# Mixer of a decoder layer: a and b columns first, the low halves of the loop on VectorE, the first taps on ScalarE

**Profiler page.** One profiled execution on the slowest core, in us unless ns is written; L12 is line 12 of the kernel. 1 busy time (PEld: TensorE's weight loads), 2 busy tenths in 40 slices (PEclk: granted clock), 3 DMA queues, 4 the chain that ended last, 5 costly groups with the idle time before them and its releaser, 6 DMA issues.

```text
span 926.3 us, 14143 instructions
## 1 busy us (share of the span) xinstructions
PE 880.8 (95%) x5436; PEld 611.6 (66%) x5436; DVE 369.5 (40%) x724; ACT 314.7 (34%) x596; POOL 131.5 (14%) x62
## 2 busy tenths in 40 slices
PE   6999896999999899989999999999999999999994
PEld 6899896989999899875554545454545445454542
DVE  3699978536533333381221221222212321222225
ACT  4654553455555544352121212221222222121222
POOL 3444422003333344300000000000000000000000
PEclk9999997999999999999999999999999999999997
DMA  9855362049567865574899999999999999999951
GB/s 253 227 137 151 101 148 46 1 118 233 156 171 279 241 188 159 175 318 185 337 369 418 387 393 379 419 417 423 421 423 420 423 420 423 420 423 420 423 211 47
DMA packets 134287, 261.86 MB, mean 283 GB/s; under 512 B 14080, under 2 KB 106976, under 8 KB 109664
## 3 DMA queue, kind: packets, MB, share of 16 engines
q1 hardware_dynamic: 134240, 261.21, 76.7%
HBM read 259.74 MB, written 1.44 MB: 282 GB/s over the span
## 4 chain that ended last, share of the span: by engine, by line
PE 81%; DVE 12%; issue 2%; ACT 2%; SPq 1%; DMA 1%; DVEq 0%; ACTq 0%
PE bank L873 24%; PE bank L520 20%; PE bank L912 12%; PE bank L844 8%; PE bank L852 7%; DVE acc L1347 3%; PE bank L695 2%; DVE wlo L1309 1%; PE bank L700 1%; DVE nbk L1359 1%; DVE acc L1345 1%; PE bank L884 1%; PE bank L889 1%; PE bank L796 1%; PE bank L836 1%
## 5 line engine op out<-in xcount | busy, mean ns | idle before, releaser
L873 PE MATMUL bank<-ring,xg 128*64 128x512 f32 x1024 | 225.3, 592 | 0.0
L873 PEld LDWEIGHTS bank<-ring,xg 128*64 128x64 f32 x1024 | 74.4, 137 | 144.8 <-issue 144.7
L520 PE MATMUL bank<-xhi,whi 128*128 128x256 f32 x576 | 168.5, 292 | 0.4 <-ACT gtmp L1170 0.4
L520 PE MATMUL bank<-xlo,whi 128*128 128x256 f32 x576 | 164.4, 285 | 0.0
L520 PE MATMUL bank<-xhi,wlo 128*128 128x256 f32 x576 | 164.3, 285 | 0.0
L1264 POOL TENSOR_TENSOR wlo<-mixw,whi 128x1024 fp32r<-128x1024 f32 x50 | 122.9, 2458 | 245.3 <-ACT whi L978 245.3
L978 ACT ACTIVATE whi<-mixw 128x1024 fp32r<-128x1024 f32 x96 | 101.3, 1057 | 65.5 <-PE bank L520 63.0
L912 PE MATMUL bank<-ring,hidT 128*64 128x512 f32 x512 | 116.9, 598 | 1.3 <-issue 1.3
L1677 DVE SCALAR_TENSOR_TENSOR yr<-bank,wslot,yr 128x512 fp32r<-128x512 f32 x64 | 45.1, 746 | 169.0 <-ACT yr L1244 169.0
L520 PEld LDWEIGHTS bank<-xhi,whi 128*128 128x128 f32 x576 | 111.7, 194 | 0.8 <-ACT gtmp L1170 0.6
L520 PEld LDWEIGHTS bank<-xlo,whi 128*128 128x128 f32 x576 | 111.8, 194 | 0.2
(11 more groups left out here) (275 smaller groups left out, 936.6 us busy)
## 6 DMA issues: line engine op xcount, KB each, us to landing
ring<-in_w_gate_e SPq DMA_DIRECT2D x64, 1024.0 KB, 9.6
ring<-in_w_up_e SPq DMA_DIRECT2D x64, 1024.0 KB, 11.7
ring<-in_w_down_e SPq DMA_DIRECT2D x64, 1024.0 KB, 11.4
mixw<-in_w_in SPq DMA_DIRECT2D x72, 512.0 KB, 4.3
mixw<-in_w_branch_b SPq DMA_DIRECT2D x8, 512.0 KB, 3.9
mixw<-in_w_branch_a SPq DMA_DIRECT2D x8, 512.0 KB, 4.0
mixw<-in_w_out SPq DMA_DIRECT2D x8, 512.0 KB, 4.1
x_nat<-in_x SPq DMA_DIRECT2D x2, 512.0 KB, 4.3
```

Source lines behind the costliest of these rows:

```text
L520: last = mm(dst, left[l], right[r], start=start and n == 0, stop=stop and n == 2, skip_group_check=True)
L873: last = mm(bank[0][64 * a:64 * a + 64, :], tokens[:, k, 64 * a:64 * a + 64], ring[:, slot + 3 * a:slot + 3 * a + 2, k * FE:(k + 1) * FE], ...
```

**Timings so far.**

| what | value |
|---|---|
| time, median of 3 runs | 927.24 us (927.08 to 927.9) |
| the profiled execution: time, span | 928.07 us, 926.3 us |
| TensorE, VectorE, ScalarE, GpSimd busy | 95%, 40%, 34%, 14% of the span |
| TensorE busy from 60 to 80 us, VectorE busy | 19.23 us, 19.15 us |
| low half of a tile on GpSimd (L1264), on VectorE (L1309), mean | 2458 ns, 1293 ns |
| a first tap (L1345), the three others (L1347) of one tile | 0.47 us, 1.52 us |
| `N` complete (end of the last L1367) | 116.1 us |
| inversion of the 16x16 blocks on VectorE (L1414 to L1437) | 127.2 to 145.3 us |
| first matmul on `U` (L695) | 155.24 us |
| eight L433 issues (blocks out), from the first issue | 116.18 us, 3.78 us |

**Computes.**

```python
def token_mixer(x, w_in, conv_w, a_log, dt_bias, norm_w, w_branch_a, w_branch_b, w_out):
    proj = x @ w_in
    (q_a, k_a, v_a, q_b, k_b, v_b, z_b, a_b, b_b, gate_a, gate_b) = jnp.split(
        proj, np.cumsum(IN_SIZES)[:-1].tolist(), axis=-1)
    y_a = moba_attention(heads_a(q_a), heads_a(k_a), heads_a(v_a)).reshape(Bsz, S, MOBA_WIDTH)
    y_b = gated_delta_net(q_b, k_b, v_b, z_b, a_b, b_b, conv_w, a_log, dt_bias, norm_w)
    merged = jax.nn.sigmoid(gate_a) * (y_a @ w_branch_a) + jax.nn.sigmoid(gate_b) * (y_b @ w_branch_b)
    return merged @ w_out

def gated_delta_net(q, k, v, z, a, b, conv_w, a_log, dt_bias, norm_w):
    # causal convolution of width 4 on each channel, then silu
    qkv = jax.nn.silu(causal_depthwise_conv(jnp.concatenate([q, k, v], axis=-1), conv_w))
    ...
    qf = l2norm(qc.reshape(...)) * (DN_KEY_DIM ** -0.5)
    kf = l2norm(kc.reshape(...))
    beta = jax.nn.sigmoid(b)
    g = -jnp.exp(a_log) * jax.nn.softplus(a + dt_bias)
    o = chunk_gated_delta_rule(qf, kf, vf, g, beta)
    ...

def chunk_gated_delta_rule(q, k, v, g, beta):
    ...
    L = jnp.where(strict, jnp.einsum('bhnid,bhnjd->bhnij', kb, k) * decay, 0.0)
    T = lax.linalg.triangular_solve(L + eye, eye, left_side=True, lower=True, unit_diagonal=True)
    ...
```

**Patch.**

- The a and b columns (`w_ab`) are loaded before x and have their own semaphore; their halves are made before those of x. TensorE first does nine matmuls on `ones`, whose result isn't used. The transpose of the convolution's weights comes after the a and b projection.
- All low halves of tiles 4 to 35 are made by VectorE; before, GpSimd made two of three up to tile 27, and tiles 33 and 35.
- In the loop over heads 1 to 7 the first tap of each convolution is made by ScalarE (`tap`).
- The first `value_turn` comes after the k projection of head 1. The key products of the last head use banks 0 and 1 and don't wait for the products before them.
- The 16x16 blocks go out in two parts, heads 0 to 5 and heads 6 and 7, 16 transfers each, before eight in all.

```diff
--- before.py
+++ after.py
@@ -245,6 +245,7 @@
 
 
     x_in = [sem("x_left_in"), sem("x_right_in")]
+    wab_in = sem("wab_in")
     ident_in, early_in, late_in, vec_in, ln1_in = (sem("ident_in"), sem("early_in"), sem("late_in"), sem("vec_in"),
                                                    sem("ln1_in"))
     mix_in = [sem(f"mix_in{n}") for n in range(8)]
@@ -256,6 +257,7 @@
     gate_vec, gate_act = sem("gate_vec"), sem("gate_act")
     cum_done, wide_done, dist_done = sem("cum_done"), sem("wide_done"), sem("dist_done")
     proj_done = sem("proj_done")
+    tap_done = sem("tap_done")
     conv_step, conv_done, act_done = sem("conv_step"), sem("conv_done"), sem("act_done")
     v_turned, vb_done, vb_scaled, z_set = sem("v_turned"), sem("vb_done"), sem("vb_scaled"), sem("z_set")
     key_done, k_turned, ssq_set, kd_set = sem("key_done"), sem("k_turned"), sem("ssq_set"), sem("kd_set")
@@ -371,9 +373,7 @@
 
         if n < 4:
             return n % 2
-        if n < Z_TILES + 4:
-            return VEC if n % 3 == 1 else POOLE
-        return VEC if n < ATT_TILES else n % 2
+        return VEC if n < ATT_TILES + 4 else n % 2
 
     def low_count(n):
 
@@ -392,9 +392,9 @@
         first = CONST["levels"][0]
         x_v = x[0].rearrange("(t p) d -> p t d", p=P)
         sp.dma_start(const[:, 0:P], table[:, 0:P]).then_inc(ident_in, 16)
+        sp.dma_start(w_ab[:], w_in_v[:, :, COL["ab"]:COL["ab"] + 16]).then_inc(wab_in, 16)
         for n in range(2):
             sp.dma_start(x_nat[:, :, n * 512:(n + 1) * 512], x_v[:, :, n * 512:(n + 1) * 512]).then_inc(x_in[n], 16)
-        sp.dma_start(w_ab[:], w_in_v[:, :, COL["ab"]:COL["ab"] + 16]).then_inc(early_in, 16)
 
         def load(n):
             sp.dma_start(mix(n), tile_of(n)).then_inc(mix_in[n % 8], 16)
@@ -423,16 +423,22 @@
                 src = w[0, bass.ds(pair * 2 + n // 3, 1)].rearrange("a (p k) n -> p (a k n)", p=P)
                 sp.dma_start(ring[:, 6 * b + n], src).then_inc(exp_in[6 * b + n], 16)
 
+        def blocks_out(first, end):
+
+            sp.wait_ge(pair_set, 5 * end)
+            for r in range(8):
+                rows = slice(16 * r, 16 * r + 16)
+                for t in range(TT):
+                    sp.dma_start(n16[r, t * H + first:t * H + end].rearrange("h i j -> i h j"),
+                                 N[rows, t, first:end, rows]).then_inc(n16_out, 16)
+
         for n in range(8, NTILES):
             load_freed(n)
+            if n == Z_TILES + 8:
+                blocks_out(0, H - 2)
             if n == Z_TILES + 9:
-
-                sp.wait_ge(pair_set, 5 * H)
-                for r in range(8):
-                    rows = slice(16 * r, 16 * r + 16)
-                    sp.dma_start(n16[r].rearrange("m i j -> i m j"),
-                                 N[rows, :, :, rows].rearrange("i t h j -> i (t h) j")).then_inc(n16_out, 16)
-                sp.wait_ge(n16_out, 8 * 16)
+                blocks_out(H - 2, H)
+                sp.wait_ge(n16_out, 2 * 8 * TT * 16)
                 sp.dma_start(nblk[:], n16.rearrange("r m i j -> (r m) i j")).then_inc(n16_in, 16)
             if n == ATT_TILES + 7:
 
@@ -530,6 +536,9 @@
                              kc == 0, kc == KC - 1)
             last.then_inc(proj_done, 1)
 
+        pe.wait_ge(const_set, 1)
+        for n in range(9):
+            mm(bank[7][:, 0:P], ones[:], ones[:], start=True, stop=True)
         pe.wait_ge(ident_in, 16)
         for b in range(4):
             if b % 2 == 0:
@@ -538,8 +547,6 @@
                 k, t = 2 * b + n // 2, n % 2
                 last = tr(bank[b][:, n * P:(n + 1) * P], x_nat[:, t, k * P:(k + 1) * P], ident)
             last.then_inc(x_turned, 1)
-        pe.wait_ge(early_in, 48)
-        tr(bank[4][:, 0:96], conv_rows[:], ident[0:96, 0:96]).then_inc(x_turned, 1)
 
         pe.wait_ge(wab_lo_set, 1)
         for k in range(KC):
@@ -548,6 +555,8 @@
             last = three(bank[5][:, 0:T], (wab[:, 0, k], wab[:, 1, k]), (xhi[:, k], xlo[:, k]), k == 0, k == KC - 1)
         last.then_inc(ab_done, 1)
 
+        pe.wait_ge(early_in, 32)
+        tr(bank[4][:, 0:96], conv_rows[:], ident[0:96, 0:96]).then_inc(x_turned, 1)
         project("vb", 0, bank[0])
         pe.wait_ge(ab_set, 1)
         for t in range(TT):
@@ -580,27 +589,31 @@
 
         def key_products(h):
 
+            last_head = h == H - 1
             pe.wait_ge(act_done, 3 * h + 3)
             pe.wait_ge(dist_done, 18)
-            if h > 0:
+            if h > 0 and not last_head:
                 pe.wait_ge(pair_set, 5 * h)
             for t in range(TT):
                 tokens = slice(t * P, (t + 1) * P)
-                last = mm(bank[3][:, t * 2 * P:(t + 1) * 2 * P], qk[:, 1, h, tokens], qk[:, :, h, tokens],
+                last = mm(bank[0 if last_head else 3][:, t * 2 * P:(t + 1) * 2 * P], qk[:, 1, h, tokens], qk[:, :, h, tokens],
                           start=True, stop=True)
             last.then_inc(key_done, 1)
-            if h > 0:
+            if h > 0 and not last_head:
                 pe.wait_ge(kd_set, h)
             for t in range(TT):
-                last = tr(bank[4][:, t * P:(t + 1) * P], qk[:, 1, h, t * P:(t + 1) * P], ident)
+                last = tr(bank[1 if last_head else 4][:, t * P:(t + 1) * P], qk[:, 1, h, t * P:(t + 1) * P], ident)
             last.then_inc(k_turned, 1)
 
         for h in range(1, H):
             pe.wait_ge(conv_done, 3 * h - 2)
             project("vb", h, bank[0])
-            value_turn(h - 1)
+            if h > 1:
+                value_turn(h - 1)
             pe.wait_ge(conv_done, 3 * h - 1)
             project("kb", h, bank[1])
+            if h == 1:
+                value_turn(h - 1)
             key_products(h - 1)
             pe.wait_ge(conv_done, 3 * h)
             project("qb", h, bank[2])
@@ -642,6 +655,9 @@
 
             if h > 0:
                 pe.wait_ge(qk_set, h * 2)
+            else:
+                pe.wait_ge(pair_set, 5 * H)
+                pe.wait_ge(kd_set, H)
             project("qa", h, bank[0])
             if h == 1:
                 for n in range(4):
@@ -658,14 +674,10 @@
             pe.wait_ge(qk_set, h * 2 + 2)
             if h > 0:
                 pe.wait_ge(att_vec, ATT_VEC * (h - 1) + 1)
-            else:
-                pe.wait_ge(kd_set, H)
             mm(bank[4][:, 0:P], qkT[:, 0, 0:P], qkT[:, 1, 0:P], start=True, stop=True)
             mm(bank[4][:, P:3 * P], qkT[:, 0, P:T], qkT[:, 1, :], start=True, stop=True).then_inc(score_done, 1)
             if h > 0:
                 pe.wait_ge(ga_set, h)
-            else:
-                pe.wait_ge(pair_set, 5 * H)
             project("ga", h, bank[3])
             pe.wait_ge(vT_set, h + 1)
             if h == 0:
@@ -960,13 +972,12 @@
         A = nc.scalar.activation
         act.sem_inc(hidT_set, 1)
         nc.scalar.preload_act_table_set("natural_log_exp_and_others")
+        act.wait_ge(wab_clear, 2)
+        act.wait_ge(wab_in, 16)
+        A(wab[:, 0, :, 0:16], w_ab[:], ACT.Copy).then_inc(wab_hi_set, 1)
         for b in range(4):
             act.wait_ge(x_turned, b + 1)
             A(xhi[:, 2 * b:2 * b + 2].rearrange("p k t -> p (k t)"), bank[b][:], ACT.Copy).then_inc(xhi_set, 1)
-            if b == 0:
-                act.wait_ge(wab_clear, 2)
-                act.wait_ge(early_in, 48)
-                A(wab[:, 0, :, 0:16], w_ab[:], ACT.Copy).then_inc(wab_hi_set, 1)
 
         def split(n):
 
@@ -978,6 +989,13 @@
             A(whi[:, n % 4].rearrange("p k c -> p (k c)"), mix(n).rearrange("p k c -> p (k c)"),
               ACT.Copy).then_inc(whi_set, 1)
 
+        def tap(k, h):
+
+            act.wait_ge(proj_done, 3 * h + k + 1)
+            act.wait_ge(act_done, 3 * h - 2 + k)
+            channel = (16, 8, 0)[k] + 72 + h
+            A(acc[:, k], bank[k][:, 0:T], ACT.Copy, scale=conv_w[:, channel:channel + 1]).then_inc(tap_done, 1)
+
         def silu(k, h):
 
             act.wait_ge(conv_done, 3 * h + k + 1)
@@ -995,10 +1013,11 @@
             act.wait_ge(k_turned, h + 1)
             if h > 0:
                 act.wait_ge(ssq_set, TT * h)
+            turned = bank[1 if h == H - 1 else 4]
             for t in range(TT):
-                A(spare[:, t * P:(t + 1) * P], bank[4][:, t * P:(t + 1) * P], ACT.Square,
+                A(spare[:, t * P:(t + 1) * P], turned[:, t * P:(t + 1) * P], ACT.Square,
                   accum_out=ssq[:, t, h:h + 1]).then_inc(ssq_set, 1)
-            A(kd0[:, h], bank[4][:, 0:P], ACT.Copy, scale=e_last[:, h:h + 1]).then_inc(kd_set, 1)
+            A(kd0[:, h], turned[:, 0:P], ACT.Copy, scale=e_last[:, h:h + 1]).then_inc(kd_set, 1)
 
         split(0)
         split(1)
@@ -1033,12 +1052,15 @@
         split(6)
         silu(2, 0)
         for h in range(1, H):
+            tap(0, h)
             split(3 * h + 4)
             silu(0, h)
             values(h - 1)
+            tap(1, h)
             split(3 * h + 5)
             silu(1, h)
             keys(h - 1)
```

(31 more changed lines are left out.)

**Forecast.** It took VectorE's order to pace the loop before, TensorE after, and the 16x16 blocks' way to end the stage. 927.2 - 2 - 3 - 4 - 2.5 - 4 - 0.5 = 911.2; predicted 911.5 us, range 906 to 919.

**Effect.** The edit saved 0.82% of the run time.

The changed kernel takes 919.51 us (median of 4 runs, 918.49 to 919.97) against 927.16 us before: the ratio is 0.9918, with a 95% interval of 0.9898 to 0.9938. So it is faster by 7.65 us, half of what was forecast. The profiled execution has a span of 917.9 us (926.3 before).

What follows compares the result with a forecast made beforehand.

Steps and rivals of the forecast that it cites:

- VectorE sets the pace of the loop and stands behind GpSimd once per head: Loop over heads: VectorE's order sets the pace; `nbk` takes 2.42 us behind GpSimd's low half, a head 10.93 us.
- A head will cost 10.0 to 10.2 us, TensorE being the limit, 4 us less over six heads: Loop over heads: VectorE drops to 9.6 to 9.9 us, TensorE needs about 9.95 us and becomes the limit.
- The start gains 2 us: Ahead of the loop: the a and b path no longer waits for the convolution's weights, 2 us less.
- The first turned value gains 3 us: TensorE's 2.0 us wait for the first turned value and the half clock after it go, 3 us.
- The last key products gain 2.5 us: Last head: TensorE's key products no longer wait 2.5 us.
- So `N` is complete about 11.5 us earlier: End of the loop: with the savings at start, turned value, loop and last key products, `N` is complete 11.5 us earlier.
- Sixteen short transfers cost as much as eight longer ones: Sending the 16x16 blocks: sixteen transfers for the last two heads cost as much as eight before, so nothing is won.
- The inversion gains 4 us: Inversion: three VectorE operations behind GpSimd (3.33, 3.27 and 1.75 us) come free, 4 us less.
- `U` arrives about 15 us earlier: After the inversion: `U`, for which TensorE waited 7.6 us, arrives about 15 us earlier.
- TensorE still waits 2 us ahead of `U`: Ahead of `U`: TensorE waits about 2 us, as the last two low halves are made behind the inversion.

**Why the prediction was half right.**

**The main cause.** The kernel is 7.65 us faster (919.51 against 927.16) because VectorE, on whose chain the 16x16 blocks and through them the inverse hang, stands behind GpSimd in fewer places. Two places carry it. In the inversion of the 16x16 blocks the operations that took 3.33, 3.27 and 1.75 us are free, and it takes 13.1 us and not 17.7; with the low halves of two attention tiles alone given back to GpSimd it took 17.2 us again and the kernel 921.81 us. In the loop over heads a head takes 10.31 us and not 10.63 on average; there the relief must pay for two more low halves of 1.13 us, and does so only together with the first taps on ScalarE: with the low halves alone back on GpSimd a head took 10.99 us (922.95 us in all), with the taps alone back on VectorE 10.96 us (924.06 us). One of the two low halves costs nothing while the taps are on ScalarE, as VectorE would wait for a tap in that time: 1.62 us with the low halves on GpSimd, 0.49 in the changed kernel. Against this the sending of the blocks in two parts costs 3.4 to 4 us: with it alone undone the blocks were there 3.4 us sooner after `N` was complete, and the kernel took 915.53 us. With the two parts the blocks land no earlier than before, at 123.7 us in both kernels. VectorE begins with them 3.8 us earlier all the same, because before they lay ready until 127.55 us, while VectorE was still at the work ahead of them.

The Trainium skill, SBUF — State Buffer, section "SBUF: two separate sides", says that VectorE and GpSimd share a port pair which the one that starts first keeps for the whole instruction. By the same section a VectorE operation with two inputs in SBUF is shut out only by a GpSimd operation that reads SBUF. The trace agrees in both: before the change `nbk` ended at 58.49 us and GpSimd's low half at 58.46, and while GpSimd filled `U` with zeros (111.77 us, 1.81 us long), which reads nothing, a low half on VectorE took its usual 1.23 us.

Point by point:

- *VectorE sets the pace of the loop and stands behind GpSimd once per head.* Right for the kernel before, and the hold came back when the low halves alone went back to GpSimd.
- *A head will cost 10.0 to 10.2 us, TensorE being the limit, 4 us less over six heads.* The size was off: 10.31 us, and 1.95 us less over six heads. The forecast took 10.93 us for every head, but two of the six took 10.2 and 9.9 us before, as the operation that stood behind GpSimd there took 1.67 and 1.47 us and not 2.4. And the limit isn't TensorE, which itself waits 0.15 us per head for VectorE, but the way from VectorE to ScalarE and back: a tap stands behind silu and the scaled values, or the squares of the keys, in ScalarE's order, so that VectorE waits 0.23 and 0.49 us per head for it.
- *The start gains 2 us.* 0.5 us: `g_wide` begins at 21.33 us and not at 21.81. The a and b products were ready in time, but in VectorE's order their copy stands behind the low half of tile 2, whose high half comes hardly earlier than before (at 14.50 us and not at 14.98, right behind the load), and the next operation, `g_u`, then took 2.41 us behind GpSimd's low half of tile 3 (0.94 us before).
- *The first turned value gains 3 us.* No gain from moving it is seen: with the turn put back alone the kernel took 919.68 us and `N` was complete 0.4 us earlier. But TensorE then waited 0.38 us for it and not 2.0, so what the wait had cost before stays open; in the trace VectorE enters the loop only 0.3 us earlier.
- *The last key products gain 2.5 us.* About 1 us: with the old banks alone `N` was complete 0.9 us later and the kernel took 921.0 us. VectorE had a low half to make in that time.
- *So `N` is complete about 11.5 us earlier.* This is the step that failed most: it was 4.4 us. Three terms of that sum were waits and half clock of TensorE, and `N` is made by VectorE, from work that TensorE for the most part had ready in time. What counts is what shortens the chain through VectorE and ScalarE: 0.3 us at the entry, 1.95 us in the loop, 1.1 us by the banks, and 1.1 us because one `qd` no longer stood behind GpSimd (1.41 us, now 0.28).
- *Sixteen short transfers cost as much as eight longer ones.* Wrong: one takes 0.42 us on SyncE's queue where it carries two heads and 0.45 us where it carries eight, so sixteen take 8.36 us (one of them 1.24) and eight 3.78. This took back all of the 4.4 us: the blocks landed at 123.7 us as before. What the forecast had not seen offsets it: that the blocks had lain ready for 3.9 us before.
- *The inversion gains 4 us.* Right: 4.6 us.
- *`U` arrives about 15 us earlier.* It lies ready 7.6 us earlier (147.5 us and not 155.1).
- *TensorE still waits 2 us ahead of `U`.* 4.0 us. The inversion ended 8.4 us earlier, the first matmul on `U` started 6.35 us earlier. Behind the inversion VectorE now makes two low halves (4.55 us with the hold by GpSimd), masks `AT` and does the first attention head's steps; ScalarE's exponential waits for these, and ScalarE's copy for the matmuls' bank stands behind it. So 1.4 of the 4.0 us are spent with `U` ready. This is read from the trace; no run took the two low halves away from there.

The direction was right, and the hold by GpSimd was rightly seen. That the time lies only half a microsecond outside the range is in part luck: `N` came 7 us later than the sum had it, and the 3.8 us at the start of the inversion came from a slack that the sum did not hold. The sum was filled with savings of the wrong engine.

**What to carry to other kernels.**

Before a wait of an engine is added to a saving, look at what ends the stage and walk back from there: a saving counts only if that chain passes through it. A small operation with the length of another engine's large one is held, and freeing it counts in full on the chain, but the work that is moved to free it has to go on top, here two low halves, of which one fits into a wait for ScalarE that the moved taps made. Where data arrives for an engine, see whether it is used at once or lies ready, before an earlier arrival is added to a saving. When a transfer is split to start earlier, count the issues of the part that stays on the path: the last part should have fewer, not as many again.

**What the runs showed of the hardware.**

- The issue time of a small transfer hardly depends on its size: 0.42 us for 16 rows of 2 pieces of 64 bytes, 0.45 us for 16 rows of 16 such pieces, one issue every 0.47 and 0.49 us (one of sixteen took 1.24 us). From issue to landing it was 1.86 us for the last of the blocks and 2.03 us for `nblk` (2.5 in the kernel before). The Trainium skill, DMA: Bandwidth & Descriptors, section "Anatomy of one DMA — SWDGE (gpsimd) path", puts a fixed cost of about 2 us on a transfer issued by GpSimd, most of it the confirmation of the last write. These two, issued by SyncE, are near that figure.
- Which operation of VectorE is held moves with small shifts in time: `nbk` (2.42 us) before, `rk` (1.99 us) with the low halves back on GpSimd and the taps on ScalarE. In two of the seven heads before it was `qd` (1.47 and 1.41 us, 0.28 when free) and in one `rk` (1.67 us).
- The half clock comes after TensorE's long wait, wherever that is. With a 4.0 us wait directly ahead of them the first 32 matmuls on `U` took 6.34 us, with a wait of 5.0 us two tiles earlier and 1.7 us directly ahead 3.81 us; at full clock 32 such matmuls took 3.74 us in the changed kernel. Part of a later start was given back so. The same wait doesn't always cost the same: with 4.0 us directly ahead they took 6.34, 6.22, 6.22 and 5.44 us in four kernels.
- With nine matmuls on constants ahead of the work (4.21 us) and the a and b columns loaded first, the a and b projection ran at full clock: granted 1.00 from 10 to 15 us where it was 0.66 before, behind waits of 1.2 and 1.5 us. Which of the two did it is not shown. Little came of it, as TensorE then waited 1.4 us for a low half and 2.1 us for the decays.
